# The last updates and the order of the last output pairs in a two-layer decoder kernel

## The edit

GpSimd gets the multiplication and the addition of the last pair of tiles (6 and 7) of the second token half; VectorE leaves them out. In that half the pairs are turned, evicted and sent in the order 0, 1, 3, 2. The number of products of ones ahead of the last turn goes from 2 to 0; that ahead of the third stays 2. The counts waited for follow the order of sending.

```diff
+OUT_ORDER = [(0, 1, 2, 3), (0, 1, 3, 2)]
...
             mlp(1)
+            pool.wait_ge(m_ready, MB["m_ffn1"] + KD + 1)
+            pool.wait_ge(r_ready, SSB["m_ffn1"] + 2)
+            last_pair = m_raw[:, KD - 2:KD, HALF[1]]
+            pool.tensor_tensor(last_pair, last_pair, r2[:, HALF[1]].rearrange("p (e c) -> p e c", e=1).to_broadcast([P, 2, HB]), ALU.mult).then_inc(x_pool, 1)
+            pool.wait_ge(x_pool, 1)
+            pool.tensor_tensor(x[:, KD - 2:KD, HALF[1]], x[:, KD - 2:KD, HALF[1]], last_pair, ALU.add).then_inc(x_pool, 1)
...
-            WARM = (6, 2, 2, 2)
+            WARM = (6, 2, 2, 0)
...
             for h in range(2):
-                for g in range(4):
+                for i, g in enumerate(OUT_ORDER[h]):
                     if h:
                         pe.wait_ge(y_ready, g + 1)
-                        for _ in range(WARM[g]):
+                        for _ in range(WARM[i]):
                             pe.matmul(psum[:, 6, 0:P], ones[:, :], ones[:, :], start=True, stop=True)
                     pe.wait_ge(m_ready, MB["m_ffn1"] + KD + (h or g == 3))
-                    pe.wait_ge(x_new, 6 * KD + KD * h + 2 * g + 2)
+                    if (h, g) == (1, 3):
+                        pe.wait_ge(x_pool, 2)
+                    else:
+                        pe.wait_ge(x_new, 6 * KD + KD * h + 2 * g + 2)
...
-                for g in range(4):
-                    act.wait_ge(yT_done, 4 * h + g + 1)
+                for i, g in enumerate(OUT_ORDER[h]):
+                    act.wait_ge(yT_done, 4 * h + i + 1)
...
                         scaled(4, 2)
                         lows(0, 1)
-                        scaled(6, 2)
+                        if (p, h) != (4, 1):
+                            scaled(6, 2)
                         added(4, 2)
                         lows(2, 3)
-                        added(6, 2)
+                        if (p, h) != (4, 1):
+                            added(6, 2)
```

More of the change, by code:

```diff
@@ L381, in trunk @@
             "pT_done", "pts_ready", "pv_done", "osn_ready", "olp_done", "olT_ready", "os_done", "os_ready"))
-        s_done, s_masked, s_max, s_neg, p_exp, p_rec, p_norm, ppT_done, ppt_ready, ov_done, o_ready = (S(n) for n in (
-            "s_done", "s_masked", "s_max", "s_neg", "p_exp", "p_rec", "p_norm", "ppT_done", "ppt_ready", "ov_done", "o_ready"))
+        s_done, s_masked, s_max, x_pool, p_exp, p_rec, p_norm, ppT_done, ppt_ready, ov_done, o_ready = (S(n) for n in (
+            "s_done", "s_masked", "s_max", "x_pool", "p_exp", "p_rec", "p_norm", "ppT_done", "ppt_ready", "ov_done", "o_ready"))
         oh_ready, ol_ready, uq_half = S("oh_ready"), S("ol_ready"), S("uq_half")
@@ L570, in _ @@
             for h in range(2):
-                for g in range(4):
-                    sp.wait_ge(y_ready, 4 * h + g + 1)
+                for i, g in enumerate(OUT_ORDER[h]):
+                    sp.wait_ge(y_ready, 4 * h + i + 1)
                     cols = slice(g * 2 * P, (g + 1) * 2 * P)
@@ L575, in _ @@
                                  yn[:, 2 * h:2 * h + 2, cols]).then_inc(d_out, 16)
-                    if h and g == 1:
+                    if h and i == 1:
                         sp.wait_ge(ys_ready, 1)
@@ L1314, in _ @@
                             mm = pe.transpose(psum[0:NS, 4 + g // 2, (2 * (g % 2) + e) * P:(2 * (g % 2) + e + 1) * P], x[:, 2 * g + e, SEQ:T], ident)
-                        if g % 2:
+                        if i % 2:
                             mm.then_inc(ysT_done, 1)
@@ L1810, in _ @@
             for h in range(2):
-                for g in range(4):
-                    act.wait_ge(yT_done, 4 * h + g + 1)
+                for i, g in enumerate(OUT_ORDER[h]):
+                    act.wait_ge(yT_done, 4 * h + i + 1)
                     act.activation(yn[:, 2 * h:2 * h + 2, 2 * g * P:2 * (g + 1) * P].rearrange("p c (e f) -> p e c f", e=2),
                                    psum[:, g, :].rearrange("p (e c f) -> p e c f", e=2, c=2), ACT.Copy).then_inc(y_ready, 1)
-                    if (h, g) == (1, 1):
+                    if (h, i) == (1, 1):
                         act.wait_ge(ysT_done, 1)
@@ L1901, in update @@
                         lows(0, 1)
-                        scaled(6, 2)
+                        if (p, h) != (4, 1):
+                            scaled(6, 2)
                         added(4, 2)
                         lows(2, 3)
-                        added(6, 2)
+                        if (p, h) != (4, 1):
+                            added(6, 2)
                         lows(4, 5)
                         lows(6, 7)
-                    dve.wait_ge(x_new, base + KD * (h + 1))
+                    dve.wait_ge(x_new, base + KD * (h + 1) - (2 if (p, h) == (4, 1) else 0))
                 if p < 4:
```

## The program it belongs to

```python
def rms_norm(x, g):
    xf = x.astype(jnp.float32)
    y = xf * lax.rsqrt(jnp.mean(xf * xf, axis=-1, keepdims=True) + EPS)
    return (y * g.astype(jnp.float32)).astype(x.dtype)
...
        h = rms_norm(x, p['pre_ffn_g'][layer])
        f, cs = conv_ffn(h, conv_prev[layer], p['w_up'][layer], p['conv_w'][layer],
                         p['conv_b'][layer], p['w_down'][layer])
        conv_new.append(cs)
        x = x + rms_norm(f, p['post_ffn_g'][layer])
    return x, ckv_new, kr_new, jnp.stack(conv_new), jnp.stack(v_rows)
```

## Where the time went without the edit

| what | value |
|---|---|
| median of 3 runs | 1397.18 us (1396.65 to 1397.39) |
| the profiled execution | 1396.48 us, span 1394.7 us |
| TensorE (PE) busy | 1369.2 us, 98% of the span |
| VectorE (DVE) busy | 893.0 us, 64% |
| ScalarE (ACT) busy | 551.4 us, 40% |
| GpSimd (POOL) busy | 174.5 us, 13% |
| granted TensorE clock | 0.999 of full speed |
| chain that ended last | PE 91%, DVE 4%, ACT 3%, issue 2% |

### Its profile

The page is one execution under the profiler, slowest core; times in us unless marked ns, Lnnn a source line. Parts: engine busy times, 40 slices in busy tenths (PEclk is TensorE's granted clock), DMA queues, the critical chain, the costliest instruction groups (busy, mean ns, idle before and its releaser), DMA issues.

```text
span 1394.7 us, 30510 instructions
## 1 busy us (share of the span) xinstructions
PE 1369.2 (98%) x11807; PEld 1298.3 (93%) x11807; DVE 893.0 (64%) x1522; ACT 551.4 (40%) x902; POOL 174.5 (13%) x338
## 2 busy tenths in 40 slices
PE   8999999999999999999999999999999999999998
PEld 7999999999999999999999955559999999999998
DVE  5544665226988888833376697673788888884334
ACT  5545443226322222233376532553732222223334
POOL 2000000000212222210000220100021222221000
PEclk9999999999999999999999999999999999999999
DMA  8432222332233333232343675102223333323322
GB/s 236 114 90 76 77 75 76 93 87 80 76 98 97 90 90 90 64 99 85 92 107 106 257 260 196 50 1 61 77 77 105 90 90 90 90 68 94 91 87 78
DMA packets 224443, 138.17 MB, mean 99 GB/s; under 512 B 12710, under 2 KB 220742, under 8 KB 223328
## 3 DMA queue, kind: packets, MB, share of 16 engines
q1 hardware_dynamic: 219944, 113.34, 28.3%
q0 software_dynamic: 4240, 23.64, 4.6%
q10 hardware_dynamic: 184, 0.13, 0.0%
HBM read 133.78 MB, written 3.67 MB: 99 GB/s over the span
## 4 chain that ended last, share of the span: by engine, by line
PE 91%; DVE 4%; ACT 3%; issue 2%; DMA 0%; ACTq 0%; DVEq 0%
PE psum L705 80%; PE psum L1112 2%; DVE kt L2213 1%; PE psum L1247 1%; PE psum L1272 1%; PE psum L895 1%; PE psum L1073 1%; PE psum L1250 1%; PE psum L1095 1%; PE psum L1261 0%; PE psum L881 0%; PE psum L833 0%; PE psum L771 0%; DMA xs<-in_x_prompt 0%; ACT wh L1331 0%
## 5 line engine op out<-in xcount | busy, mean ns | idle before, releaser
L1828 DVE TENSOR_TENSOR wl<-ws,wh 128x1024 fp32r<-128x1024 f32 x211 | 258.4, 1225 | 305.8 <-ACT wh L1334 174.6
L705 PE MATMUL psum<-xh,wh 128*128 128x260 f32 x2000 | 409.7, 284 | 3.5 <-DVE xl L1847 1.9
L705 PE MATMUL psum<-xh,wl 128*128 128x260 f32 x2000 | 407.1, 283 | 0.0
L705 PE MATMUL psum<-xl,wh 128*128 128x260 f32 x2000 | 406.3, 283 | 0.0
L705 PEld LDWEIGHTS psum<-xh,wh 128*128 128x128 f32 x2000 | 310.3, 189 | 4.7 <-issue 2.1
L705 PEld LDWEIGHTS psum<-xh,wl 128*128 128x128 f32 x2000 | 310.2, 189 | 0.0
L705 PEld LDWEIGHTS psum<-xl,wh 128*128 128x128 f32 x2000 | 309.5, 188 | 0.0
L1334 ACT ACTIVATE wh<-ws 128x1024 fp32r<-128x1024 f32 x144 | 152.0, 1056 | 297.8 <-PE psum L705 297.8
L705 PE MATMUL psum<-acth,wh 128*128 128x260 f32 x704 | 147.4, 284 | 0.6 <-DVE wl L1828 0.6
L705 PE MATMUL psum<-acth,wl 128*128 128x260 f32 x704 | 146.1, 282 | 0.0
L705 PE MATMUL psum<-actl,wh 128*128 128x260 f32 x704 | 145.9, 282 | 0.0
(11 more groups left out here) (311 smaller groups left out, 1845.6 us busy)
## 6 DMA issues: line engine op xcount, KB each, us to landing
ws<-in_w_up SPq DMA_DIRECT2D x88, 512.0 KB, 3.8
ws<-in_w_in_a SPq DMA_DIRECT2D x32, 512.0 KB, 4.1
ws<-in_w_down SPq DMA_DIRECT2D x30, 384.0 KB, 3.3
ws<-in_w_down SPq DMA_DIRECT2D x28, 320.0 KB, 3.1
ws<-in_w_out_a SPq DMA_DIRECT2D x16, 512.0 KB, 3.9
ws<-in_w_o SPq DMA_DIRECT2D x8, 512.0 KB, 4.6
xn<-in_x_prompt SPq DMA_DIRECT2D x4, 512.0 KB, 7.8
ws<-in_w_dq SPq DMA_DIRECT2D x4, 512.0 KB, 6.5
```

The costliest lines, as they stand in the source:

```text
L705: mm = pe.matmul(psum[:, 2 * slot + b, 0:HB], w, r[:, k, b * HB:(b + 1) * HB], start=st, stop=en)
L1828: dve.tensor_tensor(low_, ws[:, slot4, :], f32(high), ALU.subtract).then_inc(w_low, 1)
```

## Expected

TensorE was taken as the limit, busy 98% of the span and carrying the tail's chain of waits; 1397.18 − 0.45 gave about 1396.7 us, and 1396.8 us was predicted, range 1395.8 to 1398.2.

## On the chip

Change in run time: +0.17%.

The changed kernel took 1399.76 us (1398.07 to 1401.95, 17 runs) against 1397.28 us (1396.42 to 1399.23, 17 runs) for the kernel before beside it: a ratio of 1.0017 with a 95% interval of 1.0011 to 1.0023, so 2.5 us slower (1.5 to 3.2 us). 1396.8 us was predicted, with a range up to 1398.2 us.

A forecast was written before the change was run, and what follows sets the result against it.

The forecast's parts named there:

- dropping the two products of ones: In the tail, ahead of the last turn: takes 0.45 us off TensorE's path, and nothing fills the gap.
- GpSimd would be just in time: Tail, before the third turn: GpSimd's two passes take 1.0 to 2.0 us each, with about 2.2 us available for each.
- One of the rows behind that estimate: GpSimd's small copies, read from the profile as about 0.5 us, used to estimate 1.0 to 2.0 us a pass.
- The step that failed: Tail, before the first turn: GpSimd working beside VectorE could stretch VectorE's additions a little; no size given.
- The way to slower that the prediction named: Tail: GpSimd takes 4 us a pass, third turn near 1392.6 us, kernel about 1400.3; slower by over 0.2%: chance 0.04.

## Afterwards

### Why the prediction was wrong

The part of the kernel that matters here is its tail: once the scale of the second token half is ready, VectorE multiplies and adds pairs of tiles, and TensorE turns (transposes) each pair. Times after the scale are counted from its end.

The main cause of the slower time: GpSimd's two passes and VectorE's passes don't run beside one another, they take turns. All of them read two operands from SBUF. A VectorE pass that started while a GpSimd pass ran lasted until that pass was over and another 0.55 to 0.56 us, in the changed kernel and when GpSimd's passes were made to wait for VectorE's first addition alike (four passes, 1.59 to 1.80 us instead of 0.70). And each of these GpSimd passes ended 1.13 to 1.16 us after the end of the VectorE pass under way when it began, whatever its recorded length (1.59 to 1.83 us). The two VectorE passes held up in the changed kernel are the second multiplication and the first addition, and the first turn of the second half waits for that addition: it came 4.38 us after the scale instead of 2.20. With GpSimd's two passes left out and all else as changed, it came 2.20 us after the scale again and the kernel took 1396.76 us beside 1396.89 for the kernel before.

The Trainium skill says this in "SBUF — State Buffer", section "Who interferes with whom": a VectorE instruction with two SBUF inputs contends with a GpSimd instruction that reads SBUF, and the loser blocks rather than slows. The trace agrees, with VectorE's end 0.55 to 0.56 us after GpSimd's in each of the four cases.

The trace of the kernel before shows the same thing the other way round, with GpSimd's small copies far ahead of the tail (start, time, engine, line, operation, count):

```profile
1214.05 1.23 DVE L1828 TENSOR_TENSOR wl<-ws,wh 128x1024 fp32r<-128x1024 f32 x1
1214.10 1.21 POOL L605 COPY cs<-ab 128x2 f32 x1 [4.46 <-DVE ab L2072]
1215.19 0.69 DVE L2047 TENSOR_TENSOR actl<-pr,acth 128x520 f32 x1
1215.26 0.68 POOL L606 COPY cs<-ab 128x8 f32 x1
1215.80 0.58 DVE L2086 TENSOR_SCALAR cc<-ab,pt 128x536 f32<-128x536 f32 x1
1215.87 0.20 POOL L602 COPY ab<-pt 128x16 f32 x1
```

The first two copies began during a VectorE pass with two SBUF operands and ended 0.03 and 0.06 us after it; the third began beside a VectorE pass over one tile, with a column of scalars, and took 0.20 us although it is the largest. So the sign was there before the change. What no run varied is the number of operands in the tail itself.

The first turn had no slack to take such a delay up. In the kernel before it started 0.15 us behind the end of VectorE's first addition (1386.44 us), and in the changed kernel the same 0.15 us behind (1389.36 after 1389.21). Of the kernel before (start, time, engine, line, operation, count):

```profile
1385.75 0.69 DVE L1872 TENSOR_TENSOR x<-x,ut 128x520 f32<-128x520 f32 x1
1386.59 0.63 PE L1310 MATMUL psum<-cst,x 128*128 128x128 f32 x4
```

Point by point:

- That dropping the two products of ones (a matrix of ones multiplied by itself) ahead of the last turn shortens the chain by 0.45 us was right: done alone in the kernel before, it moved VectorE's last copy, the last compute instruction, 0.44 us earlier. In that kernel nothing took it back up to there.
- That GpSimd would be just in time, at an estimated 1.0 to 2.0 us a pass, was right: it took 1.83 and 1.61 us and was through 3.68 us after the scale, where the third turn of the kernel before started at 4.64. One of the rows behind that estimate, copies of about 0.5 us, mixes copies of 0.20 us with held ones.
- The step that failed was "VectorE's own additions, which the first turn waits for, could be stretched a little". The right waiter was named, but the stretch was left out of the sum as small. It measured 2.18 us (4.38 minus 2.20).
- A term that the prediction didn't have at all was TensorE's clock. In the 2.76 us ahead of the first turn TensorE was busy for 0.53, and after that the granted clock was 0.73 over 1.64 us and 0.50 over the next 2.00. With ten more products of ones in that gap the clock stayed at 1.00 and the stretch from first turn to last copy took 3.84 us instead of 5.49, so this cost 1.65 us. In "TensorE: Matmul & The Clock Gate", section "What's actually happening", the Trainium skill describes two clock levels with activity releasing the throttle; here the levels were 1.00 and 0.50.
- The way to slower that the prediction named, GpSimd at 4 us a pass and so a late third turn, was not what happened. The late turn was the first, whose data VectorE makes. That its price, 1400.3 us, is near the measured 1399.76 is luck.
- The new order gave a bit that wasn't counted: the third turn no longer waits for VectorE's third addition, behind whose end it started by 0.14 us in the kernel before. With GpSimd's passes left out, first turn to last copy took 3.84 us, against 4.52 before and 4.08 with only the ones dropped, so 0.24 us.

Up to the last copy the changed kernel takes 9.87 us from the scale, the kernel before 6.72. The 3.15 us between them split into 2.18 for the blocked passes, plus 1.65 for the clock, minus 0.44 for the ones and 0.24 for the order. These are successive differences between the kernels, so their sum proves nothing by itself. What supports the split is that two kernels, the one without GpSimd's passes and the one with ten more products of ones, both come to 3.84 us from first turn to last copy, and that five pieces of TensorE's chain behind the first turn take 3.63 us in the changed kernel and 2.00 with the ten products more, 1.63 us apart.

The profiled spans differ by 3.3 us (0.59 more ahead of the end of the scale, 0.44 less behind the start of the last copy), the medians by 2.5 us (1.5 to 3.2). The 0.59 us are not explained: the scale ended at 1384.98, 1385.08 and 1385.10 us in the three kernels with GpSimd's passes and at 1384.26, 1384.39 and 1384.44 in the three without, one profile each. In the changed kernel 0.5 us of it is there 14 us into the span, long before the passes run: a VectorE pass that prepares the first weight product starts at 14.21 us instead of 13.71.

### What to carry to other kernels

Before work goes from VectorE to GpSimd, ask whether VectorE's passes beside it read two operands from SBUF while GpSimd reads SBUF too. Where they did here, GpSimd's passes didn't leave VectorE's schedule but stood in it: by an estimate from where the passes end, each took about 1.1 us of it, more than the 0.70 us of VectorE's own pass. Ask next which consumer waits on the VectorE pass that is blocked; here it was the first turn, not the pair that was moved. And a wait opened ahead of TensorE near the end can cost twice, once as the wait (2.18 us) and once in the clock behind it (1.65 us).

### What the runs showed of the hardware that was not expected

- A VectorE pass already under way was not stretched when a GpSimd pass began: it took 0.70 us with GpSimd's start 0.02 us behind its own. Only the next pass was held. GpSimd's recorded start seems not to be the start of its work: its four passes, recorded with 1.59 to 1.83 us, all ended 1.13 to 1.16 us after the VectorE pass under way.
- TensorE kept its clock over a wait of 1.07 us for GpSimd when GpSimd's passes were made to wait for VectorE's first addition (granted clock 1.00 in the stretch behind it) and lost it behind the wait of 2.23 us in the changed kernel.
